# Layer-norm gain and bias on VectorE instead of ScalarE, softmax heads with one unit less in flight, and the bias-table stores at an earlier place

**Trace summary.** The page is one execution under the profiler, slowest core; times in us unless marked ns, Lnnn a source line. Parts: engine busy times, 40 slices in busy tenths (PEclk is TensorE's granted clock), DMA queues, the critical chain, the costliest instruction groups (busy, mean ns, idle before and its releaser), DMA issues.

```text
span 2752.8 us, 48136 instructions
## 1 busy us (share of the span) xinstructions
PE 2537.5 (92%) x19466; PEld 2093.0 (76%) x19466; DVE 1043.7 (38%) x2390; ACT 908.2 (33%) x1536; POOL 1057.5 (38%) x437
## 2 busy tenths in 40 slices
PE   7999999999999999999989799998978879999997
PEld 7998777999999887899988555555568675555554
DVE  3413724443441373454254423323224533232233
ACT  4334423444433352344433221221123522212112
POOL 6874424788787452378866000000016320000000
PEclk9999979999999997999999899999988989999999
DMA  7545312566654531245554899999962149999996
GB/s 238 174 149 146 117 31 93 161 193 185 195 168 156 141 123 32 92 154 184 169 146 147 328 421 421 421 421 421 421 208 95 59 189 391 421 421 421 421 421 262
DMA packets 287885, 644.10 MB, mean 234 GB/s; under 512 B 35584, under 2 KB 209792, under 8 KB 238336
## 3 DMA queue, kind: packets, MB, share of 16 engines
q1 hardware_dynamic: 284672, 635.79, 62.4%
q10 hardware_dynamic: 2176, 3.15, 0.6%
q0 software_dynamic: 896, 3.15, 0.4%
HBM read 637.85 MB, written 4.19 MB: 233 GB/s over the span
## 4 chain that ended last, share of the span: by engine, by line
PE 78%; DMA 10%; DVE 9%; ACT 2%; issue 1%; SPq 0%; POOL 0%; DVEq 0%; ACTq 0%
PE bank L570 38%; DMA wring<-in_exp_w 9%; PE bank L1095 7%; PE bank L1073 6%; PE bank L534 5%; PE bank L669 5%; PE bank L1106 3%; PE bank L1052 3%; PE bank L1065 3%; PE bank L747 2%; PE bank L603 1%; PE bank L820 1%; DVE ARENA L1951 1%; DVE XN_rounded L1550 1%; PE bank L544 1%
## 5 line engine op out<-in xcount | busy, mean ns | idle before, releaser
L2006 POOL TENSOR_TENSOR wring_rounded<-wring,wring_rounded 128x1024 fp32r<-128x1024 f32 (+1 forms) x400 | 1029.2, 2585 | 596.2 <-ACT wring_rounded L1166 595.8
L570 PE MATMUL bank<-SQ_rounded,wring_rounded 128*128 128x272 f32 (+1 forms) x3968 | 745.6, 288 | 28.8 <-POOL wring_rounded L2006 18.0
L570 PEld LDWEIGHTS bank<-SQ_rounded,wring_rounded 128*128 128x128 f32 x3968 | 624.6, 190 | 32.1 <-POOL wring_rounded L2006 14.0
L570 PE MATMUL bank<-XN_rounded,wring_rounded 128*128 128x272 f32 (+1 forms) x1984 | 569.6, 287 | 0.0
L1166 ACT ACTIVATE wring_rounded<-wring 128x1024 fp32r<-128x1024 f32 (+1 forms) x400 | 441.6, 1106 | 351.1 <-PE bank L570 341.4
L570 PE MATMUL bank<-ARENA_rounded,wring_rounded 128*128 128x272 f32 (+1 forms) x3456 | 438.1, 289 | 9.5 <-DVE ARENA_rounded L1768 4.2
L570 PEld LDWEIGHTS bank<-ARENA_rounded,wring_rounded 128*128 128x128 f32 x3456 | 433.4, 190 | 12.7 <-DVE ARENA_rounded L1768 4.4
L570 PEld LDWEIGHTS bank<-XN_rounded,wring_rounded 128*128 128x128 f32 x1984 | 377.2, 190 | 0.2
L1457 ACT ACTIVATE ARENA<-bank 128x512 f32<-128x512 f32 x128 | 76.4, 597 | 671.6 <-PE bank L1095 671.6
L1095 PE MATMUL bank<-wring,ARENA 128*32 128x512 f32 x2048 | 246.2, 598 | 40.5 <-DVE ARENA L1951 30.2
L1073 PE MATMUL bank<-ARENA 64*128 64x256 f32 x2048 | 255.7, 389 | 1.6 <-ACT ARENA L1449 1.6
(11 more groups left out here) (241 smaller groups left out, 2370.5 us busy)
## 6 DMA issues: line engine op xcount, KB each, us to landing
wring<-in_exp_w SPq DMA_DIRECT2D x256, 1024.0 KB, 18.0
ARENA<-in_exp_w SPq DMA_DIRECT2D x128, 1024.0 KB, 16.5
wring<-in_ffn_w_gate SPq DMA_DIRECT2D x44, 1024.0 KB, 5.4
wring<-in_ffn_w_up SPq DMA_DIRECT2D x44, 1024.0 KB, 8.0
wring<-in_ffn_w_down SPq DMA_DIRECT2D x32, 1408.0 KB, 6.4
wring<-in_w_in SPq DMA_DIRECT2D x14, 2048.0 KB, 7.9
wring<-in_conv_w_in SPq DMA_DIRECT2D x24, 512.0 KB, 5.3
wring<-in_attn_w_in SPq DMA_DIRECT2D x5, 2048.0 KB, 7.8
```

What stands on the lines that cost most here:

```text
L570: ins = nc.tensor.matmul(o, rounded(a_[:, k, cols]), rounded(x), start=(start and k == 0 and j == 0), stop=(stop and k == len(tiles) - 1 a ...
L2006: st.done(nc.gpsimd.tensor_tensor(rounded(low), low, part(high), ALU.subtract), wl_ready)
```

**Starting point.**

| what | value |
|---|---|
| median of 3 runs | 2747.85 us (2744.84 to 2754.77) |
| the profiled execution's own time | 2754.77 us |
| its span | 2752.8 us |
| granted TensorE clock, mean | 0.958 |
| busy: PE, PEld, DVE, ACT, POOL | 92%, 76%, 38%, 33%, 38% |
| chain of waits by engine | PE 78%, DMA 10%, DVE 9%, ACT 2%, issue 1% |
| spacing of the Exp groups on the chain, attention loop of the second block | 2.70 us for two units |
| issue of a bias-table store on ScalarE's queue, x8 | 309 / 322 / 358 ns (min, median, max), first at 601.6 us, last at 643.6 us |
| weights of the experts, time to landing | 18.0 us for 1024 KB, x256 |

**Computes.**

```python
def second_block(x, ...):
    for i in range(2):
        m = short_conv_mixer(x, ...) if i == 0 else dsa_mixer(x, ...)
        x = layer_norm(ALPHA * x + m, ln1_g[i], ln1_b[i])
        f = hier_moe(x, ...)              # 64 experts, top-1 group, top-2 in it
        x = layer_norm(ALPHA * x + f, ln2_g[i], ln2_b[i])
    return x

def layer_norm(x, g, b):
    mu = mean(x); var = mean((x - mu) ** 2)
    return (x - mu) * rsqrt(var + LN_EPS) * g + b

# dsa_mixer, per block of 128 queries (two blocks, t = 0 and 1), 16 heads of width 128,
# after an indexer has picked the top 64 keys of each query
logits = q @ c_kv.T * 128 ** -0.5 + rel_bias[t5_bucket(t - sel)]
logits = where(valid, logits, -inf)
o = softmax(logits) @ c_kv
```

**Modification.** It has three parts. Gain and bias of the four layer norms are applied by VectorE with a two-operation instruction, which comes one tile behind the multiplication by the reciprocal deviation; ScalarE does not take part after the square root, and ScalarE's first instruction of the attention waits for a mark that VectorE sets. In the attention's softmax loop all engines work one unit closer together: VectorE divides unit n-1 instead of n-2, TensorE transposes n-1 and takes values n-2 (before n-2 and n-3), ScalarE copies n-2 (before n-3), and the logits and probabilities have 2 and 3 buffers instead of 3 and 4. The eight stores of bias rows are issued by ScalarE in one go in the first mixer, after its Exp instructions, instead of one by one in the last eight steps of the feed-forward behind it.

```diff
@@ -390,8 +390,7 @@
         zn_ready = sem("mixer_input_ready")
         x_made, xh_ready, xl_ready = sem("split_input_ready"), sem("input_high_ready"), sem("input_low_ready")
         xa_ready, o_made = sem("attention_input_high_ready"), sem("head_output_ready")
-        x_at = {"attention": 3 * KD, "end": 5 * KD}
-        x_scaled = sem("scaled_tile")
+        x_at = {}
         h_loaded, norm_loaded, small_loaded = sem("h_loaded"), sem("norm_constants_loaded"), sem("smalls_loaded")
         first_gate = sem("first_gate_weights_loaded")
         cst_loaded = sem("constants_loaded")
@@ -487,7 +486,7 @@
         SC, WK = Arena(a.n)(2, SEQ), Arena(a.n + 2 * SEQ)(2, SEQ)
         O2H = a(NH2, SEQ)
         BIAS0, BIAS1 = a(NH2, P), a(NH2, SEQ)
-        RL, LG2, PR2, PT2, M8, ST2 = a(2, SEQ), a(3, SEQ), a(4, SEQ), a(2, 2, P), a(8), a(8, 4)
+        RL, LG2, PR2, PT2, M8, ST2 = a(2, SEQ), a(2, SEQ), a(3, SEQ), a(2, 2, P), a(8), a(8, 4)
 
         a = Arena()
         XTOK, XG, HS, YS, SGM, HT, PUT, PUT2 = a(2, D), a(KD, P), a(512), a(512), a(64), a(64), a(2, SEQ), a(SEQ)
@@ -960,7 +959,7 @@
                     h, t = units[n]
                     st.need(d2p)
                     turns(2 + n % 2, "act", None,
-                          [(bank[2 + n % 2][:, s * P:(s + 1) * P], PR2[:, n % 4, s * P:(s + 1) * P])
+                          [(bank[2 + n % 2][:, s * P:(s + 1) * P], PR2[:, n % 3, s * P:(s + 1) * P])
                            for s in range(t + 1)])
 
                 def values(n):
@@ -979,13 +978,13 @@
                         st.done(ins, pv_done)
 
                 scores(0)
-                for n in range(len(units) + 3):
+                for n in range(len(units) + 2):
                     if n + 1 < len(units):
                         scores(n + 1)
-                    if 2 <= n < len(units) + 2:
-                        turn_rows(n - 2)
-                    if n >= 3:
-                        values(n - 3)
+                    if 1 <= n <= len(units):
+                        turn_rows(n - 1)
+                    if n >= 2:
+                        values(n - 2)
                 for b in (4, 5):
                     claim(b)
                 st.need(xl_ready, NH2)
@@ -1192,24 +1191,13 @@
             def rms_norm(n=T):
                 deviation(RS[:, 0:n], 7, "eps_rms", n, std_ready)
 
-            def layer_norm(b, gain, bias, i):
+            def layer_norm(b):
                 for k in range(KD):
                     st.need(d2a)
                     st.done(A(SQ[:, k, 0:SEQ], R2[:, k, :], ACT.Square), sq_ready)
                 deviation(RS[:, 0:SEQ], b + 1, "eps_ln", SEQ, std_ready)
-                for k in range(KD):
-                    at = i * KD + k
-                    st.need(x_scaled)
-                    st.done(A(X2[:, k, :], R2[:, k, :], ACT.Identity, scale=small(gain)[:, at:at + 1],
-                              bias=small(bias)[:, at:at + 1]), x_tile)
-
-            def store_bias_rows(c):
-                n = P // COPIES
-                dst = table_dram[:, c * n * PITCH:(c + 1) * n * PITCH].rearrange("h (p x) -> h p x", x=PITCH)
-                src = BROW[c * NH2:(c + 1) * NH2, :].unsqueeze(1).to_broadcast([NH2, n, ROW])
-                act.dma_start(dst[:, :, 0:ROW], src).then_inc(tbl_w, 16)
-
-            def ffn(first=False, dense_next=False, next_gain=None, n=T, bias_rows=False):
+
+            def ffn(first=False, dense_next=False, next_gain=None, n=T):
 
                 if first:
                     warm(ACT.Sqrt)
@@ -1232,8 +1220,6 @@
                     high_part()
                     if f > 0:
                         high_part()
-                    if bias_rows and f >= NF - COPIES:
-                        store_bias_rows(f - NF + COPIES)
                 if first:
                     copy(BROW, 2, bank[2][:, 0:ROW])
                 st.need(hid_ready, 2)
@@ -1265,6 +1251,13 @@
                     for k in (KD - 2, KD - 1):
                         square_aside(k)
                     warm(ACT.Sqrt)
+
+            def store_bias_rows():
+                for c in range(COPIES):
+                    n = P // COPIES
+                    dst = table_dram[:, c * n * PITCH:(c + 1) * n * PITCH].rearrange("h (p x) -> h p x", x=PITCH)
+                    src = BROW[c * NH2:(c + 1) * NH2, :].unsqueeze(1).to_broadcast([NH2, n, ROW])
+                    act.dma_start(dst[:, :, 0:ROW], src).then_inc(tbl_w, 16)
 
             def gate_tile(l, g):
                 b, at = GATE_BANKS[g % 2], l * 16 + g
@@ -1326,6 +1319,8 @@
                 A(KE[:, 0], EL[:, 0:2, :], ACT.Exp)
                 A(KE[:, 1], KE[:, 1], ACT.Exp)
                 st.done(A(DEC, BC[:, :, 63:256:64], ACT.Exp), a2d)
+                if l == 0:
+                    store_bias_rows()
                 for g in range(QUARTERS_FIRST // 4):
                     gate_tile(l, g)
                     if g == 0:
@@ -1388,7 +1383,7 @@
                     high_part()
 
             def attention():
-                act.wait_ge(x_tile, x_at["attention"])
+                st.need(x_made)
                 st.done(A(rounded(SQ[:, :, 0:SEQ]), X2, ACT.Copy), xa_ready)
                 st.need(d2a)
                 st.done(A(LG2[:, 0, :], CK, ACT.Square), a2p)
@@ -1412,19 +1407,19 @@
                     copy(Q2[:, m, :], 3 + m % 4, bank[3 + m % 4][:, 0:SEQ])
                     high_part()
                 units = [(h, t) for h in range(NH2) for t in range(2)]
-                for n in range(len(units) + 4):
+                for n in range(len(units) + 3):
                     if n < len(units):
                         h, t = units[n]
                         ns = P * (t + 1)
                         st.need(d2a)
-                        st.done(A(PR2[:, n % 4, 0:ns], LG2[:, n % 3, 0:ns], ACT.Exp,
+                        st.done(A(PR2[:, n % 3, 0:ns], LG2[:, n % 2, 0:ns], ACT.Exp,
                                   scale=-1.0, bias=ST2[:, n % 8, 1:2], accum_out=ST2[:, n % 8, 2:3]), a2d)
-                    if 3 <= n < len(units) + 3:
-                        m, t = n - 3, units[n - 3][1]
+                    if 2 <= n < len(units) + 2:
+                        m, t = n - 2, units[n - 2][1]
                         copy(PT2[:, m % 2, 0:t + 1, :], 2 + m % 2,
                              bank[2 + m % 2][:, 0:P * (t + 1)].rearrange("p (a b) -> p a b", b=P), a2p)
-                    if n >= 4 and units[n - 4][1] == 1:
-                        h = units[n - 4][0]
+                    if n >= 3 and units[n - 3][1] == 1:
+                        h = units[n - 3][0]
                         st.need(bank_full["act"][4 + h % 2])
                         st.done(A(O2[:, h, :], bank[4 + h % 2][:, 0:SEQ], ACT.Copy))
                         st.done(A(rounded(O2H[:, h, :]), bank[4 + h % 2][:, 0:SEQ], ACT.Copy),
@@ -1472,17 +1467,16 @@
             for l in range(2):
                 ffn(first=(l == 0))
                 mixer(l)
-                ffn(dense_next=True, next_gain=3 * KD if l == 0 else None, n=T if l == 0 else SEQ,
-                    bias_rows=(l == 0))
+                ffn(dense_next=True, next_gain=3 * KD if l == 0 else None, n=T if l == 0 else SEQ)
             rms_norm(SEQ)
             convolution()
-            layer_norm(0, "ln1g", "ln1b", 0)
+            layer_norm(0)
             experts(0)
-            layer_norm(4, "ln2g", "ln2b", 0)
+            layer_norm(4)
             attention()
-            layer_norm(4, "ln1g", "ln1b", 1)
+            layer_norm(4)
             experts(1)
-            layer_norm(4, "ln2g", "ln2b", 1)
+            layer_norm(4)
 
 
         @block.vector
@@ -1529,15 +1523,23 @@
                     st.done(STT(out[:, k, 0:n], H[:, k, 0:n], small(gain)[:, at + k:at + k + 1], RS[:, 0:n],
                                 ALU.mult, ALU.mult), s)
 
-            def layer_norm(b):
+            def layer_norm(b, gain, bias, i):
                 st.need(bank_full["dve"][b])
                 for k in range(KD):
                     st.done(TT(R2[:, k, :], R2[:, k, :], bank[b][:, 0:SEQ], ALU.subtract), d2a)
                 mark(bank_free["dve"][b])
                 st.need(std_ready)
                 then(v.reciprocal(RS[:, 0:SEQ], RS[:, 0:SEQ]))
-                for k in range(KD):
-                    st.done(TT(R2[:, k, :], R2[:, k, :], RS[:, 0:SEQ], ALU.mult), x_scaled)
+                for k in range(KD + 1):
+                    if k < KD:
+                        st.done(TT(R2[:, k, :], R2[:, k, :], RS[:, 0:SEQ], ALU.mult))
+                        scaled = st.last
+                    if k > 0:
+                        at = i * KD + k - 1
+                        dve.wait_ge(*before)
+                        st.done(TS(X2[:, k - 1, :], R2[:, k - 1, :], small(gain)[:, at:at + 1],
+                                   small(bias)[:, at:at + 1], ALU.mult, ALU.add), x_tile)
+                    before = scaled
 
             def sum_from(b, k):
 
@@ -1770,6 +1772,7 @@
```

(23 more changed lines are left out.)

**Predicted.** TensorE, busy 92%, keeps its work, so only waits in the softmax loop and layer norms count: 5.1 - 1.3 + 1.0, stores zero, gives 4.8 us, taken as 4.5: 2752.3 us, range 2745 to 2759.

**Outcome.** Run time went up by 0.62%.

The changed kernel takes 2767.11 us in the median (2762.89 to 2771.19) against 2747.85 us. Over all its executions (22 of them) it takes 1.0062 times the time before, interval 1.0040 to 1.0085, that is 11 to 23 us slower, with 17 us in the middle. The forecast of 2752.3 us (2745 to 2759) was too low.

A forecast was written before the change was run, and what follows sets the result against it.

The forecast's parts named there:

- the cycle and its new length: Attention's softmax loop: the closed cycle takes 2.70 us per two units; 256-key copy and product add 0.32 us.
- the term made of it: Softmax loop: 16 cycles at 0.32 us more add 5.1 us; the loop one unit shorter gives back 1.3 us.
- the step that took the other engines' timing as unchanged: Softmax loop: only copy (0.26 to 0.36 us) and product (0.49 to 0.71) lengthen in the cycle, which includes the mask.
- the stores "cost zero": First mixer: eight stores at 0.32 us, 2.6 us of ScalarE, fit where it idles 5.52 us; cost zero.
- The other half of the step: Feed-forward: removing the eight stores there gives nothing, since ScalarE waits there; zero.
- the layer norms: Four layer norms: VectorE alone needs some 5.5 us against 4.5; only the last norm pays, 1.0 us.
- The rival of the prediction: Softmax loop: copies, Exps, reciprocal and mask in series, 3.6 us per two units, 14.4 us in all; slower, chance 0.10.

**Why the prediction was wrong.**

**The main cause.** The change made the kernel 17 us slower (ratio 1.0062, interval 1.0040 to 1.0085), and 10 to 11 us of that is the softmax loop of the second block's attention: with the loop alone changed the kernel took 2758.87 us against 2748.72, ratio 1.0040 (1.0025 to 1.0056), and from the end of the product in front of the loop to GpSimd's last subtraction the trace has 62.09 us against 51.71. Two units of the loop take 3.50 us instead of 2.70. About half of the loss, 5.3 us, is VectorE's mask instruction, which now runs beside GpSimd's subtraction and takes 0.89 us instead of 0.42; the other 4.8 us are the new order of the units.

**Right: the cycle and its new length; too small: the term made of it.** The prediction named the cycle that sets the period (Exp of a 256-key unit, ScalarE's copy, the values product, the scores two units further, bias, mask, Exp again) and said that with the stages one unit closer a 256-key copy and product come into it, which adds 0.32 us, 2.70 to 3.02. With only GpSimd's subtraction held back, the changed kernel ran at 3.03 us. So 0.33 us of the 0.80 is the order of the units. The whole term was 1 us short, though: the prediction had 16 cycles more costly by 0.32 us, less 1.3 us for the shorter loop, 3.8 us; with GpSimd held back the stretch was 4.8 us longer than before (56.47 to 51.71). From the first to the last 256-key Exp it took 45.81 us against 40.83, 5.0 more, but behind the last one only 0.5 us came back (6.11 to 5.65).

**Wrong: the step that took the other engines' timing as unchanged.** The prediction's cycle runs through the mask, but its sum left the mask at its duration from before and left GpSimd out. That was the largest miss: 5.3 us, by which the stretch of the loop shortened (61.76 to 56.47 us) when only GpSimd's subtraction was held back. GpSimd subtracts the low part of a head, 0.72 us, as soon as ScalarE has copied the head. Before, it lay beside VectorE's bias instruction, which has one operand in PSUM, and was over just before the mask (2149.01 to 2149.73, the mask from 2149.81); the mask took 0.42 us. In the changed loop the same subtraction begins 0.12 us before the mask of the 256-key unit starts, and the mask took 0.89 us. This is the missing 0.47 us of each period, 13.3 - 6.8 = 6.5 us over the 16 masks, of which 14 took 0.89. The mask in front of the first head's subtraction, at 2129.38, still took 0.42 us in the changed kernel, the first one beside a subtraction, at 2132.61, took 0.89. With GpSimd held back until after the mask it took 0.42 us everywhere, while the 128-key mask, which now stood beside GpSimd, went from 0.27 to 0.47. The Trainium skill, SBUF — State Buffer, section "Who interferes with whom", says that a VectorE instruction with two SBUF inputs contends with a GpSimd instruction that reads SBUF, and that the order of issue decides which of the two is blocked. The traces agree: the mask (two SBUF inputs) started second and was the one that got longer, while GpSimd took 0.72 us either way, and the bias instruction (one PSUM input) took 0.42 us both beside GpSimd and alone. The mask ended 0.29 us after GpSimd's end (2154.21 to 2154.50), less than the 0.42 us it takes alone, so about 0.13 us of its own time had passed beside GpSimd. The trace of the kernel before already had a sign of this, in the first mask of the loop, which took 2.33 us in place of 0.29:

```profile
2133.14 2.34 POOL L2006 TENSOR_TENSOR wring_rounded<-wring,wring_rounded 128x1024 fp32r<-128x1024 f32 x1 [0.47 <-ACT wring_rounded L1166]
2133.30 2.33 DVE L1830 CUSTOM_DVE_ANT_0 ARENA<-ARENA 128x128 f32<-128x128 f32 x1
```

**Wrong: the stores "cost zero".** The prediction put nothing on the eight stores of bias rows issued in one go in the first mixer; they cost 0.9 to 1.4 us. It took 8 times 0.32 us from stores that lay 6 us apart, and compared 2.6 us with 5.5 us of idle time. In one go they are not 0.32 us each: in the changed kernel the median is 1.09 us, the longest 3.77, the last ends at 316.42, and ScalarE stands for 9.87 us. Its next instruction empties a PSUM bank for TensorE and starts 4.65 us late (316.47 for 311.82). In that stretch of the first mixer the kernels with the early stores needed 0.9 to 1.4 us more than kernels with the same fall of the clock there. The other half of the step held: where the stores were taken away, TensorE's work took the same 350.0 us. With the stores alone moved the time was 1.0016 of before (1.0000 to 1.0033).

**Right: the layer norms.** Predicted was 1.0 us from the last norm and nothing from the other three. The last norm took 0.9 us longer, the stretches from one norm to the next moved by at most 0.4 us; alone, the norms gave a ratio of 1.0011 (0.9994 to 1.0028).

**The rival of the prediction came near its number for a reason that was not its own.** It gave 3.6 us for two units, by the Exps, copies, reciprocals and masks in series. The period is 3.50 us, but in it VectorE waits 0.85 us for TensorE's scores ahead of the 256-key mask, and only 0.27 us for the Exp ahead of a reciprocal. The series is not closed, and when GpSimd was held back the period fell to 3.03 us with the same waits for the Exps.

**The sum from the runs.** Loop 10.1 to 10.4 us (5.3 of it by GpSimd), stores 0.9 to 1.4, last norm 0.9: 11.9 to 12.7 us in the traces, against 11 to 23 us measured. With each kernel's times taken along their own line to a granted clock of 0.960, the change costs 14.3 us. The loop does not cost 16 times 0.80 us: there are 15 intervals between its 256-key Exps, 12 of them took 2.70 us before and 13 took 3.50 in the changed kernel, the first ones differ, and all 15 took 51.59 us against 40.83. Behind the last Exp 1.0 us came back (6.11 to 5.15), and 0.25 us more passed before the first one.

**Open.** The changed kernel's runs had a slightly lower mean granted clock, 0.9595 against 0.9607, worth about 3 us. Whether the change brings that about, or whether it is scatter between runs, the runs do not tell; the spread within one kernel, 0.955 to 0.965 for the changed one, is much larger. One place where single executions part is known: the same run of TensorE's matmuls from 367 us on, in the first mixer, took 132.98 us at a granted clock of 0.83 in the profiled execution before and 124.83 us at 0.91 in that of the changed kernel. This hides the loss when whole spans of two profiles are compared (2752.8 and 2758.0 us). What sets the clock there stays open. With GpSimd held back, the six executions had a mean clock of 0.9570 and a median of 2765.24 us, so the gain of 5.3 us is shown in the loop and not in the whole time. The range of the prediction, 2745 to 2759, was also narrow beside the 2739.71 to 2754.57 us over which the unchanged kernel scatters.

**What to carry to other kernels.**

Before moving pipeline stages against each other, list every engine's instructions in one period, those off the chain too, and look at which of VectorE's two-SBUF-input instructions will lie beside a GpSimd instruction: the duration read from the old order holds only for the old neighbours. If units alternate in size, shifting a stage by one unit changes which sizes share the cycle that sets the period; shift it with that in mind. DMA issues that cost 0.3 us each when spaced can hold the issuing engine for microseconds when they are put back to back, so spread them over places where that engine waits, as the kernel before did.

**What the runs showed of the hardware that was not expected.**

- The two-input mask instruction of VectorE over 256 elements took 0.42 us alone and 0.89 us when GpSimd's subtraction (0.72 us) had begun 0.12 us ahead of it; GpSimd's subtraction took 0.72 us in either case. The same instruction over 128 elements took 2.33 us beside a GpSimd instruction of 2.34 us, 0.27 to 0.29 without one.
- TensorE's same matmuls in one stretch of the first mixer took 124.83 us at a granted clock of 0.91 and 132.98 us at 0.83, in executions whose work there is the same.
- Eight stores of 384 KB each, issued by ScalarE back to back: issue times of 0.36 to 3.77 us, and 10.6 us in the median from issue to landing, against 0.31 to 0.36 us and 5.7 us when they were about 6 us apart.
